# Two expert loops that end at the tiles in use, with SyncE's tokens one tile ahead of its requests

## The edit

The first loop gets the conditions that the second had: it can stop from tile 44 on. Since other work follows it, each engine that leaves early raises its semaphore to the count that it would have reached, and SyncE joins the scatters and gathers before the next stage. The token of tile t+1 is given before the requests of tile t are made, the requests that a group's start makes are looked up one tile earlier (`t + 2`), and a group's 12 chunks are asked for in 6 steps of two, from 10 steps. The gating weights are loaded in 24 pieces during tiles 16 to 39. Smaller edits in the router and in the table code: the row of counting numbers is also kept in bf16, some operations are merged, and two priorities of the scheduler are set to constants.

```diff
-CE = 40
+CE = (44, 40)
-ASK = ((), (0, 1), (2,), (3,), (4,), (5, 6), (7,), (8,), (9,), (10,), (11,))
+ASK = ((), (0, 1), (2, 3), (4, 5), (6, 7), (8, 9), (10, 11))
...
                 with eng.Else():
                     for op in conds.get(("out", l, t), ()):
                         emit_op(op)
+                    if l == 0:
+                        have = [self.ends[k] for k in [(e, "x", t)] + [(e, "n", u) for u in range(t - 1, CE[0] - 2, -1)] if k in self.ends][0]
+                        full = self.ends[(e, "n", T - 1)]
+                        if have:
+                            eng.wait_ge(self.sems[e], have)
+                        for k in range(have, full, 8):
+                            eng.nop().then_inc(self.sems[e], min(8, full - k))
...
-                    if t + 1 < T:
-                        v = vload(SP_T, 2 * T + t + 1, 0, 3)
+                    if t + 2 < T:
+                        v = vload(SP_T, 2 * T + t + 2, 0, 3)
                         with e.If(v >= 2):
                             for g in (2, 3):
                                 with e.If(v == g):
-                                    r = vload(SP_T, 4 * T + g - 2, 1, len(ASK))
-                                    with e.If(r <= len(ASK) - 1):
-                                        e.wait_ge(P.sems["pe"], last_pe[t - 1].sigidx)
+                                    r = vload(SP_T, 4 * T + g - 2, 1, len(ASK) + 1)
+                                    with e.If(r <= len(ASK)):
+                                        e.wait_ge(P.sems["pe"], last_pe[t].sigidx)
                                         for k in range(1, len(ASK)):
-                                            with e.If(r <= k):
+                                            with e.If(r <= k + 1):
                                                 ask(e, g, k)
...
             regload(0)
+            token(0)
             for t in range(T):
-                token(t)
+                if t + 1 < T:
+                    token(t + 1)
                 reload(t)
...
             for t in range(T):
-                if fin and t == CE:
+                if t == CE[l]:
                     for eng in ENGS:
                         nload(eng)
-                if fin and t >= CE:
+                if t >= CE[l]:
                     P.cond = ("out", l, t)
                     P.aside(lambda: tail(t, ("out", t)))
                     P.cond = ("in", l, t)
...
+            if not fin:
+                J = A("sync", lambda e: e.nop(), writes=[(pf + "sc", t) for t in range(T)] + [(pf + "hg", i) for i in range(NH)] + [(pf + "ob_", o, h) for o in range(NO) for h in range(2)])
+                J.deps = {d for d in J.deps if not (d.is_dma and d.cond is not None)}
...
         for k, q in enumerate((2, 3, 0, 1)):
-            extra[36 + 2 * k] = lambda q=q: load(wsg[q], sg_in_d[:, :, q * 512:(q + 1) * 512], "wsg%d" % q, "wsg%d" % q, eng="pool")
-        for h in range(2):
-            extra[44 + 2 * h] = lambda h=h: load(wso[:, h * 4:(h + 1) * 4, :], sg_out_d[:, h * 4:(h + 1) * 4, :], "wso", "wso", eng="pool")
+            for h in range(4):
+                extra[16 + 4 * k + h] = lambda q=q, h=h: load(wsg[q][:, 2 * h:2 * h + 2, :], sg_in_d[:, 2 * h:2 * h + 2, q * 512:(q + 1) * 512], ("wsg%d" % q, h), "wsg%d" % q, eng="pool")
+        for h in range(8):
+            extra[32 + h] = lambda h=h: load(wso[:, h, :], sg_out_d[:, h, :], ("wso", h), "wso", eng="pool")
...
+iotab = cst("iotab", [128, 128], BF16)
...
-                dv(lambda e, k=k, q=q: e.tensor_tensor(out=ro[k][:, :, :], in0=iT.unsqueeze(1).broadcast_to([128, 8, T]), in1=tv[:, 8 * q:8 * q + 8].unsqueeze(2).broadcast_to([128, 8, T]), op=ALU.is_equal),
+                dv(lambda e, k=k, q=q: e.tensor_tensor(out=ro[k][:, :, :], in0=iT.unsqueeze(1).broadcast_to([128, 8, T]), in1=tvb[:, 8 * q:8 * q + 8].unsqueeze(2).broadcast_to([128, 8, T]), op=ALU.is_equal),
```

More of the change, by code:

```diff
@@ L72, in __init__ @@
         self.nreg = {}
+        self.ends = {}
         self.span = []
@@ L282, in emit @@
                     n[op.sem] = n.get(op.sem, 0) + 1; op.sigidx = n[op.sem]
+                if op.cond is None and (e, "n", T - 1) not in self.ends:
+                    self.ends[(e, "n", CE[0] - 1)] = n.get(e, 0)
+                elif op.cond is not None and op.cond[1] == 0:
+                    self.ends[(e, "x" if out else "n", op.cond[2])] = n.get(e, 0)
         self.sems = {e: es.enter_context(nc.semaphore("s_" + e)) for e in ENGS + ["tok"]}
@@ L332, in run @@
                     seen.add(op.cond[1])
-                    level(op.cond[1], CE)
+                    level(op.cond[1], CE[op.cond[1]])
             if e == "sync":
@@ L448, in build_program @@
         run24 = cst("run24", [128, NB]); rk = cst("rk", [128, 32]); oh24 = cst("oh24", [128, 32, NB], BF16)
-        idx = cst("idx", [128, 2, T], I32); tab = [cst("tab%d" % l, [1, 4 * T + 4], I32) for l in range(2)]
+        idx = cst("idx", [128, 2, T], I32); tab = [cst("tab%d" % l, [1, 4 * T + 4], I32) for l in range(2)]; iotab = cst("iotab", [128, 128], BF16)
         REST = cst.segs[0][0]
@@ L497, in mk_router @@
         def mk_router(pf, l, ar, rw, dst, hT, tl, lw, tv0):
-            ri = ar(pf + "ri", [128, 2, 4], I32); wv = ar(pf + "wv", [128, 4])
+            ri = ar(pf + "ri", [128, 2, 4], I32); wv = ar(pf + "wv", [128, 4], BF16)
             NR = len(rw)
@@ L545, in rt @@
                 if blk == 3:
-                    P.pr = base + 20
+                    P.pr = base + 20 if st < NS - 1 else 780.0
                     r3(st, p)
@@ L596, in r3 @@
                 dv(lambda e: e.scalar_tensor_tensor(out=wv[:, :], in0=tv0[:, st * 4:(st + 1) * 4], scalar=-128.0, in1=rks, op0=ALU.mult, op1=ALU.add), [("tv0", l, st), ("rk", st)], [n("wv")], 4)
-                dv(lambda e: e.tensor_tensor(out=lw[:, st * 4:(st + 1) * 4, :], in0=cfv("iota").unsqueeze(1).broadcast_to([128, 4, 128]), in1=wv[:, :].unsqueeze(2).broadcast_to([128, 4, 128]), op=ALU.is_equal),
-                   [n("wv"), "cf"], [("lw", l, st)], 512)
+                dv(lambda e: e.tensor_tensor(out=lw[:, st * 4:(st + 1) * 4, :], in0=iotab[:, :].unsqueeze(1).broadcast_to([128, 4, 128]), in1=wv[:, :].unsqueeze(2).broadcast_to([128, 4, 128]), op=ALU.is_equal),
+                   [n("wv"), "iotab"], [("lw", l, st)], 512)
                 if st == NS - 1:
-                    P.pr += 20
+                    P.pr = 795.0
                 dv(lambda e: e.tensor_reduce(out=V[6], in_=ex[:, :, 0:4], axis=AX.X, op=ALU.add), [n("ex")], [K[6]])
@@ L620, in build_tiles @@
             rw = [ar(pf + "rwt%d" % i, [128, 8, 2, T], BF16) for i in range(2)]; ro = [ar(pf + "rwo%d" % i, [128, 8, T], BF16) for i in range(2)]
-            px = ar(pf + "px", [128, 3, T]); ge = ar(pf + "ge", [64, NB]); gp = ar(pf + "gp", [64, 2, NB]); tv2 = ar(pf + "tv2", [64, 2]); code = ar(pf + "code", [128, 9, T])
+            px = ar(pf + "px", [128, 2, T]); tvb = ar(pf + "tvb", [128, 32], BF16); ge = ar(pf + "ge", [64, NB]); gp = ar(pf + "gp", [64, 2, NB]); tv2 = ar(pf + "tv2", [64, 2]); code = ar(pf + "code", [128, 9, T])
             def dv(fn, r, w, n=24):
@@ L643, in build_tiles @@
             dv(lambda e: e.tensor_reduce(out=tv[:, :], in_=big[:, :, :], axis=AX.X, op=ALU.add), ["big"], ["tv"], 768)
-            dv(lambda e: e.tensor_tensor(out=tv[:, :], in0=tv[:, :], in1=tv0[:, :], op=ALU.add), ["tv"] + [("tv0", l, s) for s in range(NS)], ["tv"], 32)
+            dv(lambda e: e.tensor_tensor(out=tvb[:, :], in0=tv[:, :], in1=tv0[:, :], op=ALU.add), ["tv"] + [("tv0", l, s) for s in range(NS)], ["tvb"], 32)
             b2 = P.vb("f"); b2.loose = True
@@ L647, in build_tiles @@
                 k = q % 2
-                iT = cfv("iota")[:, 0:T]
-                dv(lambda e, k=k, q=q: e.tensor_tensor(out=ro[k][:, :, :], in0=iT.unsqueeze(1).broadcast_to([128, 8, T]), in1=tv[:, 8 * q:8 * q + 8].unsqueeze(2).broadcast_to([128, 8, T]), op=ALU.is_equal),
-                   ["!cf", "tv"], ["rwo%d" % k], 8 * T)
+                iT = iotab[:, 0:T]
+                dv(lambda e, k=k, q=q: e.tensor_tensor(out=ro[k][:, :, :], in0=iT.unsqueeze(1).broadcast_to([128, 8, T]), in1=tvb[:, 8 * q:8 * q + 8].unsqueeze(2).broadcast_to([128, 8, T]), op=ALU.is_equal),
+                   ["!iotab", "tvb"], ["rwo%d" % k], 8 * T)
                 dv(lambda e, k=k: e.tensor_scalar(out=rw[k][:, :, 0, :], in0=ro[k][:, :, :], scalar1=cfv("p1"), scalar2=None, op0=ALU.mult), ["rwo%d" % k, "!cf"], [(pf + "rwt%d" % k, 0)], 8 * T)
-                dv(lambda e, k=k, q=q: e.tensor_tensor(out=rw[k][:, :, 1, :], in0=ro[k][:, :, :], in1=cfv("iota")[:, 8 * q:8 * q + 8].unsqueeze(2).broadcast_to([128, 8, T]), op=ALU.mult),
-                   ["rwo%d" % k, "!cf"], [(pf + "rwt%d" % k, 1)], 8 * T)
+                dv(lambda e, k=k, q=q: e.tensor_tensor(out=rw[k][:, :, 1, :], in0=ro[k][:, :, :], in1=iotab[:, 8 * q:8 * q + 8].unsqueeze(2).broadcast_to([128, 8, T]), op=ALU.mult),
```

(37 more changed lines are left out.)

## The program it belongs to

```python
for layer in range(2):
    y = rmsnorm(h, norm_mix_g[layer])
    y = pool_attn_mixer(y, ...) if layer == 0 else sgu_mixer(y, ...)   # gating, 128-position blocks
    h = h + y
    h = h + hier_moe(rmsnorm(h, norm_ffn_g[layer]), ...)
return rmsnorm(h, final_norm_g)

# hier_moe: top-1 of 4 groups, top-2 of the 4 experts in it, SwiGLU with 256 columns per expert
hg = einsum('nd,edf->nef', t, w_gate); hu = einsum('nd,edf->nef', t, w_up)
act = silu(hg) * hu * combine[..., None]        # two nonzero weights per token
out = einsum('nef,efd->nd', act, w_down)
```

## Baseline

| what | value |
|---|---|
| time, median of 3 runs | 2008.72 us (2008.01 to 2050.21) |
| profiled execution, its own time | 2020.63 us |
| its span on the slowest core (core 7) | 2018.5 us |
| spans of the eight cores | 1977.6 to 2018.5 us |
| PE busy, share of the span | 1699.9 us, 84% |
| chain that ended last, by engine | PE 66%, issue 13%, DVE 9% |
| PE granted clock, core 7 | 0.931 |

### Profiler output for the unedited kernel

The page is one execution under the profiler, slowest core; times in us unless marked ns, Lnnn a source line. Parts: engine busy times, 40 slices in busy tenths (PEclk is TensorE's granted clock), DMA queues, the critical chain, the costliest instruction groups (busy, mean ns, idle before and its releaser), DMA issues.

```text
span 2018.5 us, 38059 instructions; the slowest of 8 cores (1977.6 to 2018.5 us)
## 1 busy us (share of the span) xinstructions
PE 1699.9 (84%) x10142; PEld 901.4 (45%) x10142; DVE 1186.7 (59%) x2437; ACT 935.2 (46%) x1519; POOL 550.8 (27%) x780
## 2 busy tenths in 40 slices
PE   1799899898988864998999699999999973988995
PEld 1345444454443432544444345555556542544452
DVE  1674755747556434654555476677666654766675
ACT  1375646556555621433333365454445421544454
POOL 2111212112111121333334212222221221545564
PEclk9899999998999876999999899999999995988997
DMA  9856547363434692365686259987788544455532
GB/s 198 130 99 142 111 99 136 75 150 83 113 84 84 146 260 73 127 186 178 204 179 146 62 161 198 191 197 156 160 163 170 118 145 147 124 190 179 187 128 90
DMA packets 97363, 291.17 MB, mean 144 GB/s; under 512 B 27760, under 2 KB 40432, under 8 KB 94832
## 3 DMA queue, kind: packets, MB, share of 16 engines
q0 software_dynamic: 45216, 130.44, 33.6%
q1 hardware_dynamic: 51792, 157.00, 25.8%
HBM read 303.27 MB, written 135.92 MB: 218 GB/s over the span
## 4 chain that ended last, share of the span: by engine, by line
PE 66%; issue 13%; DVE 9%; ACT 4%; SPq 3%; DMA 3%; DVEq 0%; POOL 0%; POOLq 0%; ACTq 0%
PE psum L823 12%; PE psum L1022 6%; PE psum L848 6%; PE psum L1124 6%; PE psum L542 5%; PE psum L1265 5%; PE psum L1248 5%; PE psum L1298 5%; PE psum L1098 3%; PE psum L1032 3%; PE psum L536 3%; DMA wc<-ab_in 2%; SPq L727 2%; PE psum L1085 2%; PE psum L815 2%
## 5 line engine op out<-in xcount | busy, mean ns | idle before, releaser
L823 PE MATMUL psum<-wc,arena 128*128 x1584 | 377.8, 394 | 44.0 <-SPq L742 34.1
L823 PEld LDWEIGHTS psum<-wc,arena 128*128 128x128 bf16 x1584 | 156.6, 101 | 224.7 <-issue 73.8
L830 DVE SCALAR_TENSOR_TENSOR arena<-psum,arena 128x256 bf16<-128x256 f32 x198 | 95.4, 483 | 199.9 <-ACT arena L829 164.5
L1022 PE MATMUL psum<-wc 128*128 128x512 bf16 x768 | 203.6, 396 | 0.6 <-ACT wc L1025 0.6
L722 POOL DMA_INDIRECT arena<-scr,arena x102 | 118.4, 1161 | 283.5 <-DVE arena L853 217.9
L848 PE MATMUL psum<-wc,arena 128*128 x792 | 188.8, 381 | 7.5 <-ACT arena L859 6.6
L829 ACT ACTIVATE arena<-psum 128x256 f32<-128x256 f32 x198 | 76.1, 384 | 247.0 <-PE psum L823 192.2
L853 DVE TENSOR_TENSOR arena<-psum,arena 128x512 f32<-128x512 f32 x198 | 136.7, 692 | 63.3 <-PE psum L848 43.6
L1088 ACT ACTIVATE arena<-psum 128x1024 bf16<-128x1024 f32 (+1 forms) x180 | 130.3, 741 | 65.4 <-PE psum L1085 38.8
L816 ACT ACTIVATE arena<-psum 128x1024 bf16<-128x1024 bf16 x100 | 102.4, 1024 | 99.0 <-PE psum L815 93.1
L809 DVE SCALAR_TENSOR_TENSOR arena<-arena 128x1024 bf16<-128x1024 f32 x100 | 127.7, 1278 | 22.6 <-DMA arena<-scr,arena 22.6
(11 more groups left out here) (194 smaller groups left out, 2900.7 us busy)
## 6 DMA issues: line engine op xcount, KB each, us to landing
mwb<-moe_w POOLq DMA_DIRECT2D x96, 512.0 KB, 8.3
wc<-mwb SPq DMA_DIRECT2D x96, 512.0 KB, 11.7
scr<-arena SPq DMA_DIRECT2D x64, 512.0 KB, 8.6
wc<-x SPq DMA_DIRECT2D x32, 512.0 KB, 7.5
arena<-x SPq DMA_DIRECT2D x32, 512.0 KB, 6.2
wc<-scr SPq DMA_DIRECT2D x32, 512.0 KB, 7.1
arena<-scr SPq DMA_DIRECT2D x32, 512.0 KB, 7.8
wc<-ab_in POOLq DMA_DIRECT2D x8, 512.0 KB, 21.0
```

The lines of the kernel that those rows point to most:

```text
L823: r = e.matmul(bank(q), lhsT=xT[i][:, kc, :], rhs=wsl(t, q, kc), start=(kc == 0), stop=(kc == 7))
L1022: A("pe", lambda e, kc=kc: e.matmul(bank(b), lhsT=wab[q][:, kc, j * 128:(j + 1) * 128], rhs=yT[:, kc, :], start=(kc == 0), stop=(kc == 7)) ...
```

## Measured

Faster: a run takes 3.1% less time than it did.

The changed kernel took 1947.91 us (median, 1939.49 to 1977.86) against 2008.54 us, a ratio of 0.9685 with a 95% interval of 0.964 to 0.973. The profiled execution took 1945.2 us; its slowest core is now core 4 with a span of 1943.6 us, and the mean span of the eight cores fell from 1997.3 to 1925.0 us. The comparisons leave disturbed executions out.

A forecast was written before the change was run, and what follows sets the result against it. The prediction took TensorE to bound the kernel where the change acts. Its terms, -58 + 12 - 11 - 3, gave -60 us on a typical core, -49 us on the fullest, taken as -53 us: 1956 us, from 1936 to 1978 us.

The forecast's parts named there:

- The tiles that were removed: First expert loop: 55 - 45 = 10 tiles fewer, 58 us; 8 tiles or 47 us on the core with the fullest table.
- The cost of the exit: End of the first loop: delayed, cold last downward products and scatters that must land before gating loads, some 12 us added.
- Tokens and requests: SyncE's waits, 34.1 us in 13: earlier tokens and two chunks per tile remove a third, 11 us; most are late weights.
- The competition for the DMA engines: Middle of the first loop: gating weights compete with expert weights, so only a third of SyncE's waits is counted as saved.
- The rival of the forecast: Chunk bursts and gating loads delay gathers and weights: waits double (+34 us), exit costs 20 us, near 2000 us; within 2% 0.19.
- The table code: Starts of both expert loops: shorter table code saves 3 us.
- The slowest core: Whole kernel: -60 us on a typical core, -49 us on the fullest; the slowest core decides, so -53 us.

## Review

### Why the time fell, and where the prediction was right and wrong

The kernel before took 2008.54 us, the changed one 1947.91 us; the forecast was 1956 us, within 1936 to 1978. The direction and the time were right, but that the time came so close is in part luck: the tiles removed gave 14 us less than forecast and SyncE's requests 15 us more.

**The main cause is the exit of the first expert loop.** With only the exit taken out again the first loop took 336.4 us on the mean core, against 302.7 and 298.9 us in two executions of the changed kernel, while the way to the gating stage shortened by 3.0 us: the exit is worth 33 us, the largest single part of the gain. **The second cause is SyncE's requests** for the experts' weights, whose arrival it tells TensorE by a token per tile: with a group's 12 chunks of weights asked for in ten steps again instead of six, and the old token order put back, the first loop was 13.5 us and the second 12.6 us longer, 26 us together. Each figure rests on one execution of the kernel without that part, and the first loop repeats to about 4 us. Of the mean core's 72 to 77 us these two make 59 us; the way to the second loop adds 6.7 us and the end 2.0 us, and some 8 us of the second loop's gain have no cause that was shown.

**The tiles that were removed: mechanism right, count wrong.** The forecast took 55 - 45 = 10 tiles at 5.85 us, 58 us. The price of a tile was about right: without the exit the loop was 35.6 us longer and 5.1 us of the exit's own cost fell away, 40.7 us for 7.5 tiles, 5.4 us each. But the eight cores use 47 or 48 tiles in the first loop: 7.5 removed on the mean, 44 us at the forecast price. The second loop's 44 tiles were taken as a measure of the first, and the two layers use different numbers of tiles (43 to 46 in the second). TensorE's steps in the loop of 55 tiles show no difference between a tile with rows and one without, but the transfers of the kernel before do (core 7; stretch, us, busy us of PE, PEld, DVE, ACT and POOL, PEclk, DMA share, GB/s):

```profile
1090.00:1110.00 20.00, 19.52 (x118) 9.93 (x117) 11.68 (x17) 7.55 (x13) 9.63 (x9) 1.00 0.49 124
1115.00:1140.00 25.00, 25.00 (x153) 12.84 (x152) 13.47 (x20) 9.81 (x18) 7.36 (x7) 1.00 0.03 4
```

Behind 1115 us TensorE is as busy as ahead of it and almost nothing is moved. From 1115.77 us on GpSimd starts the last seven scatters of the loop, one for each of the 55 - 48 empty tiles: the count that the forecast missed could have been read ahead of it.

**The cost of the exit: 12 us forecast, 8 us measured.** From the last gate product to the last downward product it takes 9.9 us on the mean core instead of 4.8 us (a standstill of 3.72 us on core 7, then eight products at a granted clock of 0.50, in 3.57 instead of 1.89 us), and the gating stage starts 2.9 us later behind it. That the scatters lie open at the end was right, and small: the one in core 7's chain took 3.46 us, 2.11 us before, and in both a load of a gain row of 10 us (10.23 before, 10.34 after) follows it before the gating stage, which the change left alone.

**Tokens and requests: 11 us forecast, 26 us measured.** This is the term that saved the sum. The forecast, which counted a third of 34.1 us, saw rightly that the weights come late rather than the token: with the ten steps put back alone, TensorE's waits for the token returned at 14.1 us in the first loop, as much as before, and 9.4 us in the second; with the old token order put back alone they were 0.7 and 0.5 us. But it drew the wrong conclusion, that most of the waits would stay. The weights came late because their last chunks were asked for late: on core 7, with ten steps put back, the last two of one group were asked for at 1754.89 us, when TensorE had stood still since 1753.69 us before the tile that needs them, and with six steps at 1734.91 us, four tiles ahead. In the changed kernel core 7's 34.1 us of waits in 13 became none. And a wait costs more than its length: behind one of 8.22 us, in the run with ten steps, the granted clock was 0.50 and the 16 products took 6.52 us instead of 3.62 us, so it cost 11 us.

**The competition for the DMA engines: real, smaller than feared.** On core 7 their busy share from 870 to 1010 us rose from 0.62 to 0.87, and two tiles lost 10.4 us to a late gather; on the mean core TensorE's waits behind gathers in the first loop rose from 0.8 us to 9.0 and 6.5 us in the two executions of the changed kernel. With the gating weights loaded in six transfers in tiles 32 to 42 instead of 24 pieces in tiles 16 to 39, the first loop took 294.9 us, without a later gating stage. That is 4 to 8 us less than in these two executions, which themselves differ by 3.8 us, so the size is not settled, and 4.6 us of the waits stayed. With the 24 pieces kept and the ten steps of requests put back there were none. So the pieces are not the only cause: whether the faster requests crowd the gathers, or only take away the waits for weights behind which late gathers were hidden, no run separates, but part of what the requests gained came back as waits behind gathers. The rival of the forecast, waits that double and a time near 2000 us, had its collision but not its size.

**The table code: 3 us forecast, 6.7 us measured, all at the second loop.** The way from the gating stage to the second loop fell from 48.9 to 42.3 us. In the trace of core 7 about 2.9 us of that are VectorE's shorter way from the last router logits to the indices (29.5 to 26.6 us), and 2.7 us come from the order of instructions: the small store of the router's weights went out at 1621.71 us, 12.7 us before the indices were ready, where it went out after them before, and the gather no longer waits for it (3.5 us from index to gather, now 0.8 us). At the first loop the gather also starts 6.0 us earlier, and nothing came of it: the gain row, asked for at 776.42 us and landing 8.35 us later, now ends last. This part is read from the traces; no run took it apart.

**The slowest core.** The forecast lowered its sum of 60 us for a typical core to 53 us for the slowest. The mean span of the profiled executions fell by 72 us and the median time by 60.6 us, so that discount was of the right kind: the slowest core of the profiled execution before, core 7, gained 91 us (that execution took 2020.63 us, 12 us more than the median), and core 4, which gained 51 us, is slowest now.

### What to carry to other kernels

An early exit should be priced from the number of iterations that its own data needs, which the transfers of the empty iterations may already show, not from a neighbouring loop, and the exit itself from one that the trace already shows. When a wait is on weights that a token announces, see when the last piece is asked for and not only which instruction waits: asking earlier removed waits of 14 and 9 us in the two loops, and putting back the old order of the tokens alone brought back waits of less than 1 us. A transfer that is moved earlier meets whatever runs there, and an instruction made earlier only helps if the next thing on the chain (here a row of gains) is early too.

### What the runs showed of the hardware

With ten steps of requests, one wait of 8.22 us for weights cost TensorE 2.9 us more in the products behind it: the 16 took 6.52 against 3.62 us, granted clock 0.50, 14 of them 0.43 us apart from start to start. In the changed kernel, behind a pause of 4.60 us for a gather, the eight downward products took 3.43 us instead of 1.89 us and the next 16 gate products 3.62 us again. On core 4 a gather stood in the chain that ended last with 5.71 us at the start of the first loop before, and with 17.14 and 19.61 us in the middle of it after, beside the gating pieces and the groups' chunks:

```profile
902.68 17.14 DMA arena<-scr,arena
...
967.93 19.61 DMA arena<-scr,arena
```
